# Hybrid attention and MoE kernel: low parts shared out anew, key tasks between the value tiles, sixteen modulation sums moved to the merge

## The chip, the cores and the metric

One core of a Trainium2 chip runs the whole program. The metric is the device time of one execution in microseconds (us). Engines by their names in the rows: PE is TensorE's matmuls and PEld its weight loads, DVE is VectorE, ACT is ScalarE, POOL is GpSimd, SP (SPq) is SyncE, which here issues the loads of weights. Everything is float32. Some products split both operands into a high part (fp32r, a rounded float32) and a low part, the rest, and add three fp32r matmuls.

## What is computed

Two layers over 512 tokens (256 latent ones, tiles 0 and 1, and 256 context ones, tiles 2 and 3) of width 1024. Cut to what matters here:

```python
mod = silu(c) @ ada_w[l] + ada_b[l]          # 6 x 1024 columns, for latent and for context tokens
h = modulate(rms_norm(x), shift, scale)
p = h @ w_in[l]                              # ckv+kr, kd, vd, cq, qd, gates
kv = rms_norm(p[ckv]) @ mla_w_ukv            # 8 heads: 64 key columns, 64 value columns each
q  = rms_norm(p[cq]) @ mla_w_uq              # 8 heads: 64 + 32 rotary columns
# per-head norms, gains and rotary positions (latent tokens only) on q, k, kd, qd
o_m = softmax(q k^T) v ; o_d = (softmax_1 - lam * softmax_2) vd
y = (sigmoid(g_a) * (o_m @ w_o_mla) + sigmoid(g_b) * (norm(o_d) @ w_o_diff)) @ w_out
x = x + gate * y
x = x + gate2 * grouped_moe(modulate(rms_norm(x), ...))   # 16 experts, top 2, and a shared one
```

The context rows of the second layer make keys and values only, so it has queries of two tiles.

## The kernel before

All engines run hand-ordered instruction streams, and wait for each other by counting semaphores. A layer is: norm and transposes (`hidden_t`), preparation (`prep`), attention, merge of the branches (`merge`), output projection (`out_proj`), a second norm, router, shared expert, experts, combine.

**Preparation** walks a list of tasks (`norm_tasks`), one token tile each. The early ones are ckv, cq, kd, qd (tiles 0 to 3; cq and qd in the second layer only tiles 0 and 1). Then come the value projections vd of four tiles, and then the late ones, uq (two halves a tile) and ukv (two halves a tile, whose right half of each head is the value). For each task: TensorE projects into a PSUM bank (`project`), ScalarE squares it (line 1244), VectorE sums the squares (`sums`), POOL makes the root (`roots`, lines 2056 and 2058), VectorE scales and applies the gain (`scale`), POOL rotates for latent tiles (`gains`, lines 2034 to 2039; for ckv the 32 rotary columns), TensorE transposes three tasks later (`task_t`, T_LAG = 3), ScalarE copies out (`evac_t`). VectorE and POOL take for task i: low parts due, sums or roots of task i + 1, then scale or gains of task i, in this order. Six PSUM banks go round.

**Low parts.** cq, kd, qd and vd are split products (`SPLIT`): 24 matmuls of 512 columns a tile, three for each of 8 rows of k. The 128x4096 weight is split in four pieces of 1024 columns, p = k // 2. ScalarE writes the high piece (line 1212), and VectorE (p = 0, 1) or POOL (p = 2, 3) the low one, in place of the weight (`split_low`, line 520). TensorE waits for a piece where it is first needed (`split_project`, lines 643 to 647). Pieces of the next kind are done during the tasks of this one.

**Modulation sums.** The chunks ada0 to ada11 of a layer (512 columns each) are products of a vector and a matrix, which VectorE makes as sums of weighted rows (`ada_work`, line 1548: one instruction for each k and stream, 16 a chunk in the first layer, 8 where only latent tokens are modulated). Their columns are added up over partitions by TensorE (`ada_columns`, line 587), and biased by VectorE (`ada_flush`). ADA_PREP and ADA_MERGE say which chunks are summed in which phase, PREP_STEPS and MERGE_STEPS how many instructions follow each task or half block.

**Weights** arrive in six slots: four of W, KTM (slot 4) and VS (slot 5). `layer_chunks` is the order in which SyncE issues the loads, each with its slot. A load waits until the slot's former chunk is done (`chunk_free`), and the queue is in order, so what stands behind waits too. KTM and VS serve as slots only from the end of a layer's attention on (line 1022).

**Merge** has 8 blocks b of 128 output columns. TensorE makes two gate products (48 matmuls), columns of modulation chunks that are done, and the two branch products (om, od). ScalarE makes tanh of the gates and the high part of the next block's gate weight (line 1335). VectorE makes the low parts of block b + 1 (line 1764), then the gated product j = 0 (line 1779), sums, the gated product j = 1, sums. POOL adds the two (line 2113). Gate weights g0 and g2 serve blocks 0 to 3, g1 and g3 blocks 4 to 7; these are loaded when g0 and g2 are done. The output projection (line 803) waits for POOL's last addition.

## Time and profile before

| | us |
|---|---|
| median of three runs | 1799.43 (1798.06 to 1803.52) |
| the profiled execution | 1795.63 |
| its span, first to last instruction | 1793.5 |
| TensorE busy | 1592.9 (89%) |
| VectorE, ScalarE, POOL busy | 1128.4, 806.6, 554.6 |
| mean granted TensorE clock | 0.938 |

Times in the rows below count from the span's start. A row of a timeline is: start, duration, engine, line, operation, output<-input, shape, number of instructions merged, and in brackets the engine's idle time before it with what ended it. A row of grouped instructions ends in: busy us in total, mean ns of one, idle time before. Busy shares are averages over stages with different limits; what an edit is worth is read from the stage that it touches.

### The profile page before, as it was taken

To read this page: it belongs to the slowest core of one execution; us is meant where nothing else is said; L and a number is where in the kernel's file an instruction comes from. 1 tells how busy PE (TensorE), PEld (TensorE's weight loads), DVE (VectorE), ACT (ScalarE), POOL (GpSimd) and SP (SyncE) were. 2 spreads that over 40 slices of the span, in tenths; PEclk is the share of its full clock that TensorE was granted. 3 is DMA by queue.
4 is the path that set the end of the run, shared out by engine and by line. 5 is a ranking of instruction groups with operands and counts; after the bars stand their busy time and mean duration, and the time that the engine had idled before them with its cause. 6 is when DMAs were issued, how large, how long until landed. Compare 5 with 4: busy or idle time off the path is not lost.

```text
span 1793.5 us, 20932 instructions
## 1 busy us (share of the span) xinstructions
PE 1592.9 (89%) x7058; PEld 1175.3 (66%) x7058; DVE 1128.4 (63%) x1761; ACT 806.6 (45%) x1203; POOL 554.6 (31%) x479
## 2 busy tenths in 40 slices
PE   7888899799999898999999368789889889999993
PEld 3667557567654644888887256646787658888873
DVE  5577468756741324888888456437663438888883
ACT  2321255521100203888888343135421128888883
POOL 1565530000100010444444456460000104444442
PEclk9898999999999899999999679899899899999997
DMA  9242320124260063899998444230246087999982
GB/s 392 96 188 82 123 89 1 40 102 188 94 247 35 0 274 149 315 415 402 405 405 350 171 183 188 106 124 19 94 188 258 17 335 293 386 368 386 370 327 82
DMA packets 36629, 371.52 MB, mean 207 GB/s; under 512 B 4304, under 2 KB 4432, under 8 KB 16720
## 3 DMA queue, kind: packets, MB, share of 16 engines
q1 hardware_dynamic: 32672, 356.47, 50.7%
q0 software_dynamic: 3600, 13.11, 2.0%
q8 instruction: 40, 0.66, 0.2%
q10 hardware_dynamic: 288, 1.05, 0.1%
q14 instruction: 29, 0.24, 0.0%
...
## 4 chain that ended last, share of the span: by engine, by line
PE 72%; POOL 10%; DVE 9%; DMA 3%; issue 3%; ACT 2%; SPq 0%; DVEq 0%; POOLq 0%
PE PS L921 10%; PE PS L923 10%; PE PS L922 10%; PE PS L860 5%; PE PS L803 5%; PE PS L790 4%; PE PS L629 3%; PE PS L875 2%; POOL RR L2058 2%; PE PS L778 2%; PE PS L780 2%; PE PS L779 2%; POOL W_R L520 2%; PE PS L645 2%; PE PS L706 2%
## 5 line engine op out<-in xcount | busy, mean ns | idle before, releaser
L923 PE MATMUL PS<-VS_R,HT_R 128*128 128x512 f32 x768 | 302.0, 393 | 0.0
L1383 ACT ACTIVATE VS_R<-W 128x1024 fp32r<-128x1024 f32 x256 | 265.3, 1064 | 60.1 <-PE PS L923 52.6
L2132 POOL TENSOR_TENSOR W_R<-W,VS_R 128x1024 fp32r<-128x1024 f32 x64 | 162.1, 2533 | 324.3 <-ACT VS_R L1383 324.3
L1912 DVE TENSOR_TENSOR W_R<-W,VS_R 128x1024 fp32r<-128x1024 f32 x192 | 241.6, 1299 | 31.2 <-ACT VS_R L1383 29.0
L921 PE MATMUL PS<-VS_R,OT_R 128*128 128x512 f32 x512 | 203.7, 398 | 0.0
L922 PE MATMUL PS<-W_R,OT_R 128*128 128x512 f32 x512 | 200.9, 392 | 0.0
L923 PEld LDWEIGHTS PS<-VS_R,HT_R 128*128 128x128 f32 x768 | 145.7, 190 | 31.4
L921 PE MATMUL PS<-VS_R,HT_R 128*128 128x512 f32 x256 | 104.8, 409 | 8.1 <-DVE HT_R L1939 6.7
L922 PEld LDWEIGHTS PS<-W_R,OT_R 128*128 128x128 f32 x512 | 97.1, 190 | 19.5
L921 PEld LDWEIGHTS PS<-VS_R,OT_R 128*128 128x128 f32 x512 | 97.2, 190 | 19.3
L2113 POOL TENSOR_TENSOR QT<-STG 128x512 f32<-128x512 f32 (+1 forms) x16 | 21.4, 1340 | 245.9 <-DVE STG L1779 245.9
L1244 ACT ACTIVATE STG<-PS 128x512 f32<-128x512 f32 (+2 forms) x56 | 30.6, 546 | 147.5 <-PE PS L647 103.9
L778 PE MATMUL PS<-X_R,KTD_R 128*128 128x512 f32 (+1 forms) x256 | 92.3, 361 | 3.0 <-issue 2.9
L646 PE MATMUL PS<-W_R,X_R 128*128 128x512 f32 x224 | 93.8, 419 | 0.0
L1342 ACT ACTIVATE STG<-PS 128x512 f32<-128x512 f32 (+1 forms) x32 | 15.7, 489 | 172.9 <-PE PS L780 172.9
L1287 ACT ACTIVATE STG<-PS,MB 128x512 f32<-128x512 f32 (+1 forms) x96 | 59.1, 616 | 70.3 <-DVE MB L1695 55.8
L790 PE MATMUL PS<-OT,W 128*128 128x512 f32 (+1 forms) x256 | 89.2, 503 | 0.0
L780 PE MATMUL PS<-X_R,W_R 128*128 128x512 f32 (+1 forms) x256 | 87.2, 341 | 0.0
L779 PE MATMUL PS<-HT_R,KTD_R 128*128 128x512 f32 (+1 forms) x256 | 87.1, 340 | 0.0
L860 PE MATMUL PS<-HT,W 128*128 128x512 f32 (+1 forms) x256 | 84.0, 487 | 0.0
L1912 DVE TENSOR_TENSOR QT_R<-QT,VS_R 128x1024 fp32r<-128x1024 f32 x48 | 76.4, 1618 | 5.1 <-ACT VS_R L1383 5.1
L1912 DVE TENSOR_TENSOR KTM_R<-KTM,VS_R 128x1024 fp32r<-128x1024 f32 x48 | 74.1, 1571 | 4.3 <-ACT VS_R L1383 4.3
...
## 6 DMA issues: line engine op xcount, KB each, us to landing
W<-in_moe_w_gate SPq DMA_DIRECT2D x32, 2048.0 KB, 8.3
W<-in_moe_w_up SPq DMA_DIRECT2D x32, 2048.0 KB, 13.9
QT<-in_moe_w_down SPq DMA_DIRECT2D x16, 2048.0 KB, 9.9
KTM<-in_moe_w_down SPq DMA_DIRECT2D x16, 2048.0 KB, 9.6
W<-in_ada_w SPq DMA_DIRECT2D x12, 2048.0 KB, 8.8
W<-in_w_g SPq DMA_DIRECT2D x8, 2048.0 KB, 7.5
KTM<-in_ada_w SPq DMA_DIRECT2D x6, 2048.0 KB, 7.8
VS<-in_ada_w SPq DMA_DIRECT2D x5, 2048.0 KB, 12.1
```

Source lines behind the costliest of these rows:

```text
L646: mm(ps[:, :], XHI[:, k, xs], wl[:, k, :], start=False, stop=False)
L778: mm(ps[:, 0:n], GHI[j][:, k, :], XHI[:, k, 0:n], start=(k == 0), stop=False)
L779: mm(ps[:, 0:n], GHI[j][:, k, :], XLO[:, k, 0:n], start=False, stop=False)
L780: last = mm(ps[:, 0:n], wl[:, k, :], XHI[:, k, 0:n], start=False, stop=(k == KD - 1))
L790: last = mm(ps[:, 0:n], w[:, k, b * P:(b + 1) * P], OT[:, j, k, 0:n], start=(k == 0), stop=(k == 3))
L860: last = mm(ps[:, 0:n], w[j][:, k, f * P:(f + 1) * P], HT[:, k, 0:n], start=(k == 0), stop=(k == KD - 1))
L921: mm(ps[:, :], xh[:, xs], wh[:, ws], start=first, stop=False)
L922: mm(ps[:, :], xh[:, xs], wl[:, ws], start=False, stop=False)
L923: last = mm(ps[:, :], xl[:, xs], wh[:, ws], start=False, stop=final)
L1383: fn(HIGH[p], ESLOT[3 * j + x][:, 1024 * p:1024 * (p + 1)], ACT.Copy).then_inc(e("e_high"), 1)
L1912: tt(ELOW[3 * j + x][:, cols], ESLOT[3 * j + x][:, cols], HIGH[p], ALU.subtract).then_inc(e("e_low"), 1)
L2132: gt(ELOW[3 * j + x][:, 3072:4096], ESLOT[3 * j + x][:, 3072:4096], HIGH[3], ALU.subtract).then_inc(e("e_plow"), 1)
```

## The change

Three things, and what they need.

1. The low pieces get new owners (`low_event`): POOL makes pieces 0 and 1 of cq and of kd, and in the first layer all four of kd; VectorE makes all others, so all of qd and vd. ScalarE makes the four high pieces in the first two tasks (in one task where there are two tiles), not one a task (`split_pieces`).
2. The late tasks begin with ukv, and the value tile of vd follows each pair of ukv halves (`values_after`); uq comes last. Before, the four value tiles came first, then uq, then ukv. VectorE and POOL no longer treat the boundary between early and late tasks apart.
3. In the first layer chunk ada8 moves from the preparation to the merge, 16 instructions, so the merge's blocks 0 to 7 all have 16 (before, block 7 had none). The steps in the preparation are spread anew. In both layers the slots and the order of the loads change: ada5 is loaded into VS during preparation, qd and ukv share slot 0 with ckv, and in the second layer ada11 stands ahead of g1 and g3.

The diff:

```diff
--- before.py
+++ after.py
@@ -153,18 +153,16 @@
 def layer_chunks(l):
 
 
+    prep = [(l, name, s) for name, s in (
+        ("ckv", 0), ("cq", 1), ("ada4", 2), ("kd", 3), ("ada5", 5), ("qd", 0), ("ada6", 2), ("vd", 1), ("ada7", 3), ("ukv", 0),
+        ("uq", 2), ("om", 0), ("od", 1), ("g0", 3), ("g2", 2), ("ada8", 5), ("ada9", 4), ("ada10", 5), ("ada11", 4))]
+    end = [(l, name, s) for name, s in (
+        ("out0", 5), ("out1", 3), ("back", None), ("shd", 4), ("shg", 0), ("shu", 1))]
+    gates = [(l, "g1", 3), (l, "g3", 2)]
     if l == 0:
-        order = [(0, f"ada{n}", n) for n in range(4)]
-        order += [(0, name, s) for name, s in (
-            ("ckv", 0), ("cq", 1), ("ada4", 2), ("kd", 3), ("ada5", 0), ("qd", 2), ("ada6", 1), ("vd", 0), ("ada7", 3), ("uq", 1),
-            ("ada8", 2), ("ukv", 0), ("om", 3), ("od", 2), ("g0", 1), ("g2", 0), ("ada9", 4), ("ada10", 5), ("ada11", 4))]
-        order += [(1, "ada0", 5), (0, "g1", 1), (0, "g3", 0), (1, "ada1", 4), (1, "ada2", 5), (1, "ada3", 4)]
-        order += [(0, "out0", 5), (0, "shd", 4), (0, "back", None), (0, "shg", 1), (0, "out1", 3), (0, "shu", 0)]
-        return order
-    return [(l, name, s) for name, s in (
-        ("ckv", 0), ("cq", 1), ("ada4", 2), ("kd", 3), ("ada5", 0), ("qd", 2), ("ada6", 1), ("vd", 0), ("ada7", 3), ("uq", 1),
-        ("ukv", 2), ("om", 3), ("od", 0), ("g0", 1), ("g2", 2), ("ada8", 4), ("ada9", 5), ("ada10", 4), ("g1", 1), ("g3", 2),
-        ("ada11", 5), ("out0", 5), ("shd", 4), ("back", None), ("shg", 1), ("out1", 3), ("shu", 0))]
+        return ([(0, f"ada{n}", n) for n in range(4)] + prep + [(1, "ada0", 5)] + gates +
+                [(1, "ada1", 4), (1, "ada2", 5), (1, "ada3", 4)] + end)
+    return prep + gates + end
 
 
 def mod_streams(l, n):
@@ -174,10 +172,10 @@
 
 
 
-ADA_PREP = [[(0, n) for n in range(4, 9)], [(1, n) for n in range(4, 8)]]
-ADA_MERGE = [[(0, n) for n in range(9, 12)] + [(1, n) for n in range(4)], [(1, n) for n in range(8, 12)]]
-PREP_STEPS = [[2] * 4 + [5] * 4 + [4] * 8 + [5] * 4, [2] * 4 + [4] * 2 + [2] * 4 + [4] * 2 + [0] * 4]
-MERGE_STEPS = [[8] * 14 + [0] * 2, [3] * 10 + [2] + [0] * 5]
+ADA_PREP = [[(l, n) for n in range(4, 8)] for l in range(DEPTH)]
+ADA_MERGE = [[(0, n) for n in range(8, 12)] + [(1, n) for n in range(4)], [(1, n) for n in range(8, 12)]]
+PREP_STEPS = [[1] * 4 + [5] * 4 + [2] * 8 + [6] * 4, [1] * 4 + [2] * 2 + [2] * 4 + [0] * 2 + [4] * 4]
+MERGE_STEPS = [[8] * 16, [3] * 10 + [2] + [0] * 5]
 
 
 FIRST_PE = 3 * P
@@ -194,18 +192,22 @@
 
 
 SPLIT = ("cq", "kd", "qd", "vd")
-DVE_LOWS = (0, 1)
-
-
-def split_pieces(l, i):
+
+
+def low_event(l, kind, p):
+
+    return "pool_wl" if p < {"cq": 2, "kd": 4 if l == 0 else 2}.get(kind, 0) else "dve_wl"
+
+
+def split_pieces(l, i, engine):
 
 
     nq = TILES if l < DEPTH - 1 else LTILES
     counts = (TILES, nq, TILES, nq)
     for kind, n in zip(SPLIT, counts):
         if i < n:
-            per = 4 // n
-            return [(kind, p) for p in range(per * i, per * (i + 1))]
+            when = {"act": (0, 0, 1, 1), "dve": (0, 1, 2, 3), "pool": (0, 0, 1, 2) if kind == "kd" else (0, 1, 2, 3)}[engine]
+            return [(kind, p) for p in range(4) if when[p] * n // 4 == i and (engine == "act" or low_event(l, kind, p) == engine + "_wl")]
         i -= n
     return []
 
@@ -217,9 +219,17 @@
     tasks += [("cq", t, 0) for t in range(nq)]
     tasks += [("kd", t, 0) for t in range(TILES)]
     tasks += [("qd", t, 0) for t in range(nq)]
-    late = [("uq", t, h) for t in range(nq) for h in range(2)]
-    late += [("ukv", t, h) for t in range(TILES) for h in range(2)]
+    late = [("ukv", t, h) for t in range(TILES) for h in range(2)]
+    late += [("uq", t, h) for t in range(nq) for h in range(2)]
     return tasks, late
+
+
+def values_after(l, i):
+
+
+    early, late = norm_tasks(l)
+    i -= len(early)
+    return i // 2 if 0 <= i < 2 * TILES and i % 2 else None
 
 
 def attention_units(l):
@@ -510,9 +520,6 @@
             s = ring[l, kind][0]
             return WR[:, CHUNK * s:CHUNK * (s + 1)]
 
-        def low_event(p):
-            return "dve_wl" if p in DVE_LOWS else "pool_wl"
-
         def split_low(eng, name, op, l, kind, p):
 
             after(eng, "act_wh", (l, kind, p))
@@ -641,7 +648,7 @@
                 xs = slice(t * P, (t + 1) * P)
                 for k in range(KD):
                     after(pe, "act_wh", (l, kind, k // 2))
-                    after(pe, low_event(k // 2), (l, kind, k // 2))
+                    after(pe, low_event(l, kind, k // 2), (l, kind, k // 2))
                     mm(ps[:, :], XHI[:, k, xs], wh[:, k, :], start=(k == 0), stop=False)
                     mm(ps[:, :], XHI[:, k, xs], wl[:, k, :], start=False, stop=False)
                     last = mm(ps[:, :], XLO[:, k, xs], wh[:, k, :], start=False, stop=(k == KD - 1))
@@ -668,20 +675,24 @@
                 after(pe, "dve_hT", (l, 0, KD - 2))
                 after(pe, "act_hT", (l, 0, KD - 1))
                 done = 0
+                e = len(early)
                 for i, (kind, t, half) in enumerate(tasks):
-                    if i == len(early):
-                        for tt in range(TILES):
-                            project(l, "vd", tt, 0)
-                            ada_columns(l, "prep", len(early) - 2 + tt)
-                        while done < i:
-                            task_t(l, done, tasks[done])
-                            done += 1
+                    if (kind, t, half) == ("ukv", 0, 0):
+                        after(pe, "act_T", (l, TILES - 1))
+                    if (kind, t, half) == ("uq", 0, 0):
                         after(pe, "act_T", (l, TILES + nq_of(l) - 1))
                     project(l, kind, t, half)
-                    if 2 <= i < len(early):
+                    if 2 <= i < e:
                         ada_columns(l, "prep", i - 2)
-                    elif len(early) + 2 <= i < len(early) + 4:
-                        ada_columns(l, "prep", i)
+                    elif kind == "ukv" and half and t:
+                        ada_columns(l, "prep", e + t - 1)
+                    elif kind == "ukv" and not half and t < 2:
+                        ada_columns(l, "prep", e - 2 + t)
+                    elif (kind, t, half) == ("uq", 0, 1):
+                        ada_columns(l, "prep", e + TILES - 1)
+                    tt = values_after(l, i)
+                    if tt is not None:
+                        project(l, "vd", tt, 0)
                     if i - T_LAG >= done:
                         task_t(l, done, tasks[done])
                         done += 1
@@ -1017,7 +1028,7 @@
                         sp.wait_ge(sem(f"y_gathered{t}"), 32)
                 if old is not None:
                     chunk_free(sp, *old)
-                elif s >= WSLOTS:
+                if s >= WSLOTS and name != "ada5":
 
                     after(sp, "pe_O", ("O", now, "d", nq_of(now) - 1))
                 src = source(l, name)
@@ -1223,17 +1234,8 @@
                 for i, (kind, t, half) in enumerate(tasks):
                     if kind == "ckv":
                         hidden_high(t)
-                    for piece in split_pieces(l, i):
+                    for piece in split_pieces(l, i, "act"):
                         split_high(*piece)
-                    if i == len(early):
-                        for tt in range(TILES):
-                            key = ("proj", l, "vd", tt, 0)
-                            ps = bank_read(act, key)
-                            sig(fn(VS[:, 1, tt, :], ps[:, :], ACT.Copy), "act_vd", (l, tt))
-                            last_read(key, "act_vd", (l, tt))
-                        while done < i:
-                            evac_t(done, tasks[done])
-                            done += 1
                     ps = bank_read(act, ("proj", l, kind, t, half))
                     if kind == "ukv":
                         sig(fn(VS[:, 0, t, 256 * half:256 * (half + 1)].rearrange("p (h d) -> p h d", h=4),
@@ -1242,6 +1244,12 @@
                         after(act, "dve_ss", (l, i - 2))
                     n = {"ckv": OFF_KD, "uq": 384}.get(kind, 512)
                     sig(fn(SQ[i % 2][:, 0:n], ps[:, 0:n], ACT.Square), "act_sq", (l, i))
+                    tt = values_after(l, i)
+                    if tt is not None:
+                        key = ("proj", l, "vd", tt, 0)
+                        ps = bank_read(act, key)
+                        sig(fn(VS[:, 1, tt, :], ps[:, :], ACT.Copy), "act_vd", (l, tt))
+                        last_read(key, "act_vd", (l, tt))
                     if i - T_LAG >= done:
                         evac_t(done, tasks[done])
                         done += 1
@@ -1529,7 +1537,7 @@
 
             def ada_work(l, phase, step):
 
-                for earlier in range(step // 2 * 2 if phase == "merge" else step - 1):
+                for earlier in range(step // 2 * 2 if phase == "merge" else step - (step < len(norm_tasks(l)[0]))):
                     for done in ada_share(l, phase, earlier)[1]:
                         ada_flush(*done)
                 for l, n, k, s in ada_share(l, phase, step)[0]:
@@ -1653,22 +1661,18 @@
 
                 sums(0)
                 for i in range(len(tasks)):
-                    for kind, p in split_pieces(l, i):
-                        if p in DVE_LOWS:
-                            split_low(dve, "dve_wl", tt, l, kind, p)
+                    for piece in split_pieces(l, i, "dve"):
+                        split_low(dve, "dve_wl", tt, l, *piece)
                     if tasks[i][0] == "ckv":
                         hidden_low(tasks[i][1])
-                    if i + 1 < len(tasks) and i + 1 != len(early):
+                    if i + 1 < len(tasks):
                         sums(i + 1)
                     scale(i)
-                    if i == len(early) + 4:
+                    if i == len(early) + 2 * TILES + 2:
                         ada_flush(*ADA_PREP[l][-1])
-                    if i < len(early):
-                        ada_work(l, "prep", i)
-                    if i + 1 == len(early):
-                        for tt_ in range(TILES):
-                            ada_work(l, "prep", len(early) + tt_)
-                        sums(i + 1)
+                    step = i if i < len(early) else values_after(l, i)
+                    if step is not None:
+                        ada_work(l, "prep", step if i < len(early) else len(early) + step)
 
             def gate_diagonals(l, which):
                 m0 = 16 if which == 0 else 40
@@ -2091,14 +2095,11 @@
 
                 roots(0)
                 for i in range(len(tasks)):
-                    for kind, p in split_pieces(l, i):
-                        if p not in DVE_LOWS:
-                            split_low(pool, "pool_wl", gt, l, kind, p)
-                    if i + 1 < len(tasks) and i + 1 != len(early):
+                    for piece in split_pieces(l, i, "pool"):
+                        split_low(pool, "pool_wl", gt, l, *piece)
+                    if i + 1 < len(tasks):
                         roots(i + 1)
                     gains(i)
-                    if i + 1 == len(early):
-                        roots(i + 1)
 
             def attention(l):
                 for t in range(nq_of(l)):
```

## Rows read from the trace of the kernel before

**Rows 1.** The page, part 4: the chain that ended last, by engine.
```profile
PE 72%; POOL 10%; DVE 9%; DMA 3%; issue 3%; ACT 2%; SPq 0%; DVEq 0%; POOLq 0%
```

**Rows 2.** Line 645, what its engine's idle time ended with: us, times.
```profile
  POOL W_R L520: 37.7, 13
```

**Rows 3.** Groups of instructions by shape, whole span, low parts in preparation.
```profile
L520 POOL TENSOR_TENSOR W_R<-W,QT_R 128x1024 fp32r<-128x1024 f32 x8 | 21.2, 2663 | 0.0
L520 DVE TENSOR_TENSOR W_R<-W,KTM_R 128x1024 fp32r<-128x1024 f32 x8 | 10.7, 1333 | 0.0
```

**Rows 4.** Timeline of TensorE, first cq tile of layer 0.
```profile
68.16 0.77 PE L645 MATMUL PS<-KTM_R,X_R 128*128 128x512 f32 x1 [4.99 <-POOL W_R L520]
```

**Rows 5.** Timeline of POOL, early tasks of layer 0.
```profile
54.90 2.24 POOL L2069 TENSOR_TENSOR KR<-KR,CST 128x32 f32<-128x32 f32 x1
...
60.93 0.46 POOL L2056 TENSOR_SCALAR RR<-SS 128x1 f32<-128x1 f32 x2
...
69.52 2.35 POOL L520 TENSOR_TENSOR W_R<-W,KTM_R 128x1024 fp32r<-128x1024 f32 x1
```

**Rows 6.** Timeline of ScalarE: first cq tile, last qd tiles of layers 0, 1.
```profile
74.95 0.60 ACT L1244 ACTIVATE STG<-PS 128x512 f32<-128x512 f32 x1 [12.84 <-PE PS L647]
...
157.69 0.60 ACT L1244 ACTIVATE STG<-PS 128x512 f32<-128x512 f32 x1 [5.55 <-PE PS L647]
...
1132.76 0.60 ACT L1244 ACTIVATE STG<-PS 128x512 f32<-128x512 f32 x1 [3.01 <-PE PS L647]
```

**Rows 7.** The chain in order of time: start, us; attention's first matmuls, both layers.
```profile
246.16 5.40 PE PS L706 x8
...
1212.06 3.78 PE PS L706 x4
```

**Rows 8.** Timeline of VectorE: modulation sums alone, and beside POOL's low part.
```profile
83.04 3.39 DVE L1548 SCALAR_TENSOR_TENSOR STG<-W,CS,STG 128x512 f32<-128x512 f32 x5
...
88.75 4.20 DVE L1548 SCALAR_TENSOR_TENSOR STG<-W,CS,STG 128x512 f32<-128x512 f32 x3
```

**Rows 9.** DMA issues of SyncE: KB each, us from issue to landing.
```profile
W<-in_mla_w_ukv SPq DMA_DIRECT2D x1, 1024.0 KB, 4.9
...
KTM<-in_ada_w SPq DMA_DIRECT2D x1, 2048.0 KB, 7.7
VS<-in_ada_w SPq DMA_DIRECT2D x1, 2048.0 KB, 12.1
```

**Rows 10.** Stretches of 2 us: busy by engine; third number from the end: granted clock.
```profile
455.00:457.00 2.00, 2.00 (x11) 2.00 (x11) 2.00 (x2) 0.00 (x0) 0.00 (x0) 0.50 0.83 180
...
461.00:463.00 2.00, 2.00 (x5) 0.87 (x4) 0.00 (x0) 0.00 (x0) 0.00 (x0) 0.85 0.23 98
```

**Rows 11.** Timeline of POOL: second and sixth root of uq, layer 0.
```profile
195.90 0.47 POOL L2056 TENSOR_SCALAR RR<-SS 128x4 f32<-128x4 f32 x2 [0.38 <-DVE SS L1606]
...
215.65 0.47 POOL L2056 TENSOR_SCALAR RR<-SS 128x4 f32<-128x4 f32 x2
```

**Rows 12.** Timelines of four engines, merge of layer 0, blocks 2 to 4.
```profile
424.40 6.41 DVE L1548 SCALAR_TENSOR_TENSOR RT<-KTM,CS,RT 128x512 f32<-128x512 f32 x8
...
427.15 5.77 SPq L1029 DMA_DIRECT2D W<-in_w_g  x2
...
440.00 1.06 ACT L1335 ACTIVATE KTD_R<-W 128x1024 fp32r<-128x1024 f32 x1 [4.01 <-DMA W<-in_w_g]
...
454.86 3.55 PE L587 MATMUL PS<-CST,RT 128*128 128x1 f32 x16 [2.73 <-DVE RT L1548]
```

**Rows 13.** Timelines of VectorE and TensorE, end of the merge of layer 0.
```profile
522.45 0.69 DVE L1779 SCALAR_TENSOR_TENSOR STG<-STG,PS 128x512 f32<-128x512 f32 x1 [7.11 <-PE PS L790]
...
527.93 27.73 PE L803 MATMUL PS<-VS,QT 128*128 128x512 f32 x64 [2.20 <-POOL QT L2113]
```

**Rows 14.** Timelines of VectorE and SyncE, merge of layer 1, blocks 2 and 3.
```profile
1317.13 0.96 DVE L1545 TENSOR_SCALAR RT<-KTM,CS 128x512 f32<-128x512 f32 x1
...
1317.99 3.21 SPq L1029 DMA_DIRECT2D W<-in_w_g  x2
```

## The prediction

> **What bounds the kernel now.** I read the page's chain first: TensorE carries 72% of it, POOL 10% and VectorE 9% [rows 1]. So an edit pays only where TensorE stands idle, or runs at its lower clock because it stood idle. Next I read TensorE's own waits at the split projections: 37.7 us in 13 waits end with a low part that POOL delivers [rows 2]. POOL needs 2.66 us for a piece of low part, VectorE 1.33 us [rows 3]. The first of these waits is 4.99 us long [rows 4]. POOL's timeline shows why: its third and fourth piece stand behind the rotary work of two tiles, and the fourth ends at 69.52 + 2.35 = 71.87 us [rows 5]. The clock comes on top. After an idle time of 2.73 us at 454.86 [rows 12] the granted clock is 0.50 of full (1.2 instead of 2.4 GHz), and it comes back between 461 and 463 us [rows 10]: some 6.5 us at half speed, 3.2 us lost. After an idle time of 2.20 us [rows 13] nothing of the kind is seen. I count 3.2 us for each new idle time above 2.7 us.
>
> **Early tiles (ckv, cq, kd, qd), layer 0.** Before, the last qd tile is read at 157.69 us [rows 6]. I replay the queues with the change.
> - First cq tile. POOL now has pieces 0 and 1. It does its first root until 52.7, piece 0 until 55.1, the second root until 56.4, the first rotary (54.90 to 60.93 before, 5.9 us [rows 5]) until 62.3, piece 1 until 64.7. TensorE idles about 3 us. VectorE's piece 3 follows its scaling of tile 2, which needs POOL's third root (65.9): it is ready at 68.5. The tile ends at 72 instead of 74.9. With less time at half clock that is 3.3 us.
> - The first modulation chunk is finished two tasks later, so its columns leave the gap ahead of kd: 2.5 us, and the next chunk's leave no new one.
> - First qd tile. POOL's two pieces behind two diff-key rotaries go to VectorE. Its piece 3 waits for the scaling of kd tile 2 and is ready some 5.5 us after the last kd tile; TensorE needs it after 4.1 us. Idle 1 to 2 us, where it was about 9: 6.5 us, and 1.3 us of clock after it.
> - Price: all four kd pieces are POOL's in layer 0. Beside POOL's low part three modulation sums take 4.20 us where five alone take 3.39 us [rows 8], so a piece costs VectorE up to 2.2 us. Cover: VectorE's work per cq tile is 4.8 us against TensorE's 5.7 us, and it catches up in kd. I take 0.7 us.
> Sum 13.6 - 0.7 = **12.9 us**. The Trainium skill (GPSIMD Engine Reference, Specifications) says POOL shares SBUF interfaces with VectorE and contends with its instructions of two SBUF inputs; taken at its worst, with both additional pieces beside sums and nothing to cover them, the term would be 13.6 - 4.4 = 9.2 us.
>
> **Early tiles, layer 1.** The last qd tile is read at 1132.76 us [rows 6]. In the same way: first cq tile 5.0 us and 0.8 us of clock, first kd tile (two pieces each) 1.5 us, first qd tile 6.8 us, then 0.5 us of clock, less 0.5 us of contention: **14.1 us**.
>
> **Late tasks.** Attention starts at 246.16 and at 1212.06 us [rows 7], that is 88.5 and 79.3 us after the reads just named. What the change makes of it:
> - The key weights ukv go into the slot of qd and are needed right behind the last qd tile. Their load can only be issued when that tile is done, and takes 4.9 us [rows 9]. No work covers it but one transpose: 4.5 us idle and 3.2 us of clock, in each layer. Before, vd stood there, with its waits for POOL's pieces; these waits go, as all vd pieces are VectorE's and have 10 us more.
> - Then keys and values alternate: two halves of ukv (1.72 us), two transposes (0.44) and one value tile (5.46) make 9.8 us, all TensorE's. POOL's key work of 1.6 us a half hides below it.
> - Columns that follow a key tile now wait for sums which VectorE does behind that tile: 1.5 us in layer 0, 3 us and 3.2 us of clock in layer 1.
> - The uq tasks end the phase, bound by POOL: from the second root at 195.90 to the sixth at 215.65 [rows 11] it is 4.9 us a rotated task. Its second root starts at 9.4 us after the first uq matmul (6.4 before), behind six modulation sums.
> From the last qd tile on I get 144.7 + 4.5 + 12.6 + 32.5 + 39.2 = 233.5 us for layer 0 and 81.2 us for the whole phase in layer 1. So the late phase costs 0.3 to 1 us in layer 0 and 1.9 us in layer 1; I take 1.0 and 1.9. Since neither was seen in this order, bounds are -5 us (all columns hidden) and +6 us for each layer.
> Preparation: 12.9 + 14.1 - 2.9 = **24.1 us gained**.
>
> **Merge, layer 0.** Sixteen more sums of 0.68 us. Inside blocks 0 to 6 the number per block is as before. Two places pay.
> - SyncE's queue. In front of the load of g1 stands that of the next layer's ada0, which now waits for ada10, and this is summed one block later: VectorE ends there at 424.40 + 6.41 = 430.8 us, where g1 went out at 427.15 [rows 12]. Worse, three 2 MB loads then stand in line: alone one lands in 7.7 us, behind another in 12.1 us from nearly the same issue [rows 9], 4.8 us each. g3 lands at 430.8 + 7.7 + 9.6 = 448.1 instead of 440.0, where ScalarE takes it [rows 12]. VectorE's low part, its sums and the columns on TensorE at 454.86 follow [rows 12]: **8.1 us**.
> - The end. Block 7 had no sums. Now eight stand between VectorE's two gated products, of which the first is at 522.45 and the second ends in POOL's last addition, for which the output projection waits [rows 13]. Eight sums and the product take 5.4 us, the block's matmuls 3.4: 2.0 us, and the idle time of 2.20 us becomes 4.2, so 3.2 us of clock. **5.2 us**; 2 if the clock holds.
> **Merge, layer 1.** ada11 now goes ahead of g1 in the queue. Its slot is free when ada9 is summed, at 1317.13; g1 went out at 1317.99 [rows 14]. It goes out no later but lands 4.3 us later, and so does g3, on which the chain hangs: **4.3 us**. Nothing below zero is in sight for these three: no wait ahead of g1 is taken away.
>
> **Sum.** 24.1 gained, 17.6 lost: 6.5 us. The profiled execution took 1795.63 us (span 1793.5), 3.8 us below the median of the three runs, 1799.43. I set the difference against the median: **1793 us**.
>
> **Rivals.**
> - *The loads in the merge hide.* If g1 and g3 need not wait (VectorE sums ada10 faster, or the transfers share the engines without harm to the one in front), 12.4 us come back: 1780.5 us. For it: TensorE has 8 us of other matmuls in block 3. Against it: before the change it already idles 2.73 us behind g3.
> - *VectorE becomes the bound.* It gets 1.33 us pieces for POOL's, but each stands behind a scaling that needs POOL's root. If these come 2 us later than I replay, the first cq, kd and qd tiles wait beyond 2.7 us and the clock falls too: 5 us at four places, 20 us, and 1813 us, slower. It decides from 1.7 us of delay on at each place. For it: VectorE's stretched sums [rows 8]. Against it: in cq and kd VectorE now has fewer sums.
> - *The late phase gives back more.* Uncovered ukv loads, late columns and a POOL chain with TensorE at half clock beside it cost 5 us more in all: 1798 us, no change.
> - That the change doesn't take work from POOL isn't possible in layer 1 and the qd and vd pieces; only kd of layer 0 goes the other way.
>
> **Chances.** Forecast 0.52 (own range 1786 to 1801), loads hidden 0.17, late phase 0.14, VectorE 0.17. About 0.3%, 5.4 us, is what a measurement of this kernel can tell from no change. The forecast lies near that border: I give 0.31 of its 0.52 to faster. Faster 0.31 + 0.17 = 0.48, within 0.35, slower 0.17. The range reaches to the hidden loads below and a part of the way to the VectorE case above, 1779 to 1807.
>
> **What would show it.** TensorE's waits for POOL's low part fall from 37.7 to below 12 us. The last qd tile is read near 145 us, attention starts near 234 us. A gap of 4 to 5 us ends with the DMA of ukv in each layer. ScalarE takes g3 some 17 us after VectorE's sums of block 2, and the output projection starts 4 us behind the last merge matmul. It is wrong if the gap at g1 is missing, or if a wait for VectorE's low part of over 3 us stands at the first tiles.

## Result, and the profile after

The changed kernel takes **1803.45 us** (median of 20 executions, 1795.19 to 1808.08); the kernel before took 1799.57 us beside it. The ratio is **1.002**, interval 1.0011 to 1.0028: 4 us slower, where 1793 us was forecast. Twelve more executions on another chip gave 1801.35 us, ratio 1.001 (0.9996 to 1.0024). So the sign of the forecast was wrong, while the time lies in its range. Both differences (3.9 and 1.0 us) are smaller than the 5.4 us that the prediction itself took for no change, to which it gave 0.35. The profiled execution has a span of 1796.1 us against 1793.5.

The page's chain by engine, after [rows 1]:

```profile
PE 76%; DVE 10%; POOL 4%; DMA 4%; issue 3%; ACT 2%; SPq 0%; DVEq 0%; POOLq 0%
```

POOL has gone from 10% of the chain to 4%, and the total is no less. TensorE's waits over the whole span (us in all, times, longest), after [rows 2]:

```profile
PE PS L789 <- issue: 12.0, 3, 7.0
...
PE PS L636 <- DMA W<-in_mla_w_ukv: 7.9, 2, 4.3
...
PE PS L652 <- DVE W_R L527: 7.1, 5, 2.3
...
PE PS L814 <- POOL QT L2114: 6.1, 2, 4.7
...
PE PS L652 <- POOL W_R L527: 2.8, 3, 1.4
```

And two rows of the same view before the change (L778 is L789 after, L803 is L814):

```profile
PE PS L803 <- POOL QT L2113: 3.6, 2, 2.2
...
PE PS L778 <- issue: 2.9, 2, 2.6
```

The 37.7 us of waiting for low parts are 9.9 us, most of them now for VectorE's. One wait is new, for ukv (L636), and two have grown: at the gates from 2.9 to 12.0 us, ahead of the output projection from 3.6 to 6.1 us.

Now the same moments as before, in order. Low parts by shape, last column but one the mean in ns, after [rows 3]:

```profile
L527 DVE TENSOR_TENSOR W_R<-W,KTM_R 128x1024 fp32r<-128x1024 f32 x12 | 16.1, 1342 | 0.0
L527 POOL TENSOR_TENSOR W_R<-W,QT_R 128x1024 fp32r<-128x1024 f32 x6 | 14.7, 2468 | 0.0
...
L527 POOL TENSOR_TENSOR W_R<-W,KTM_R 128x1024 fp32r<-128x1024 f32 x4 | 11.4, 2862 | 0.0
```

ScalarE's timeline after: last qd tile of both layers [rows 6] and g3's arrival [rows 12].

```profile
139.06 0.60 ACT L1246 ACTIVATE STG<-PS 128x512 f32<-128x512 f32 x1 [4.85 <-PE PS L654]
...
434.57 1.06 ACT L1343 ACTIVATE KTD_R<-W 128x1024 fp32r<-128x1024 f32 x1 [3.33 <-DMA W<-in_w_g]
...
1123.72 0.60 ACT L1246 ACTIVATE STG<-PS 128x512 f32<-128x512 f32 x1 [4.84 <-PE PS L654]
```

The chain in order of time, after: attention's start in both layers [rows 7].

```profile
232.01 5.51 PE PS L717 x8
...
1207.43 5.91 PE PS L717 x8
```

SyncE's timeline after, merge of layer 0 [rows 12]: chunk ada0 of layer 1, then both gates.

```profile
417.15 0.33 SPq L1040 DMA_DIRECT2D VS<-in_ada_w  x1
417.52 1.71 SPq L1040 DMA_DIRECT2D W<-in_w_g  x2
```

VectorE's timeline after, end of that merge [rows 13]. The eight sums (4.06 us and what is around them) stand between the two gated products at 517.09 and 522.54.

```profile
517.09 0.69 DVE L1783 SCALAR_TENSOR_TENSOR STG<-STG,PS 128x512 f32<-128x512 f32 x1 [7.11 <-PE PS L801]
...
518.56 4.06 DVE L1556 SCALAR_TENSOR_TENSOR RT<-KTM,CS,RT 128x512 f32<-128x512 f32 x6
522.54 0.68 DVE L1783 SCALAR_TENSOR_TENSOR STG<-STG,PS 128x512 f32<-128x512 f32 x1
```

TensorE's timeline after: ukv; merge [rows 12]; projection [rows 13]; router (L828, L836) and shared expert (L871).

```profile
143.80 3.53 PE L636 MATMUL PS<-W,OT 128*128 128x512 f32 x4 [4.34 <-DMA W<-in_mla_w_ukv]
...
432.19 0.77 PE L789 MATMUL PS<-X_R,KTD_R 128*128 128x512 f32 x1 [4.66 <-issue]
449.43 2.35 PE L594 MATMUL PS<-CST,RT 128*128 128x1 f32 x16 [3.77 <-DVE RT L1556]
...
525.05 16.06 PE L814 MATMUL PS<-VS,QT 128*128 128x512 f32 x32 [4.67 <-POOL QT L2114]
...
596.45 12.85 PE L828 MATMUL PS<-CST,HT 128*128 128x16 f32 x64 [1.24 <-ACT HT L1189]
609.14 6.33 PE L836 MATMUL PS<-CST,HT 128*128 128x128 f32 x32
...
632.51 16.93 PE L871 MATMUL PS<-HT,W 128*128 128x512 f32 x32
```

And the last three before the change, from the same view; the prediction uses none of these rows:

```profile
594.63 10.62 PE L817 MATMUL PS<-CST,HT 128*128 128x16 f32 x64 [1.27 <-ACT HT L1178]
605.09 5.28 PE L825 MATMUL PS<-CST,HT 128*128 128x128 f32 x32
...
626.99 13.98 PE L860 MATMUL PS<-HT,W 128*128 128x512 f32 x32
```

The same 64, 32 and 32 matmuls take 2.2, 1.0 and 2.9 us more. Stretches of 4 us say why (third number from the end: granted clock). After:

```profile
608.00:612.00 4.00, 4.00 (x21) 4.00 (x21) 2.13 (x9) 1.44 (x4) 0.00 (x0) 0.50 0.00 0
612.00:616.00 4.00, 4.00 (x22) 3.70 (x21) 3.42 (x22) 3.23 (x6) 0.00 (x0) 0.68 0.01 4
...
632.00:636.00 4.00, 4.00 (x8) 2.00 (x8) 2.88 (x14) 0.00 (x0) 0.89 (x1) 0.50 0.00 0
```

Before:

```profile
608.00:612.00 4.00, 4.00 (x25) 3.04 (x24) 3.42 (x21) 3.08 (x6) 0.00 (x0) 0.95 0.02 4
...
632.00:636.00 4.00, 4.00 (x10) 1.71 (x9) 1.19 (x6) 0.60 (x1) 2.86 (x3) 1.00 0.91 357
```

The granted clock is at its lower level, 1.2 GHz ("half clock" below), from about 598 us on in both kernels, but comes back some 6 us later in the router (within 612 to 616 us in place of 608 to 612), and it falls once more at 632 us, with no more idle time there.

The table has the lengths of the stages, each from TensorE's first matmul of one to its first of the next (ckv L636, attention L717, merge L789, projection L814, router L828, shared expert L871, experts L904), worked out from TensorE's timeline. In the head is the number of profiles of each kernel; the first value is from the first profile, in brackets stands the second (for after the furthest of the other two).

| us | before (2) | after (3) | gates first (2) | gates, 112 sums (2) | gates, ukv (2) |
|---|---|---|---|---|---|
| preparation, layer 0 | 201.7 (199.4) | 189.0 (to 190.4) | 187.5 (191.8) | 195.5 (195.4) | 185.4 (184.9) |
| merge, layer 0 | 163.4 (163.6) | 174.2 (to 174.5) | 166.2 (165.6) | 165.7 (166.1) | 166.0 (167.4) |
| projection | 66.7 (66.7) | 71.4 (71.0) | 72.8 (72.8) | 66.8 (67.1) | 72.9 (71.4) |
| router | 15.6 (15.6) | 18.9 (18.9) | 17.2 (17.2) | 15.6 (15.6) | 17.2 (18.9) |
| shared expert | 93.9 (93.9) | 97.2 (97.2) | 93.9 (93.9) | 93.9 (93.9) | 93.9 (97.2) |
| experts | 343.3 (343.2) | 341.2 (341.1) | 343.1 (343.0) | 343.5 (343.6) | 343.1 (341.2) |
| preparation, layer 1 | 164.7 (164.7) | 153.7 (154.2) | 156.8 (154.1) | 154.2 (154.1) | 151.1 (154.2) |
| merge, layer 1 | 89.7 (91.5) | 95.8 (95.6) | 90.1 (89.8) | 89.8 (89.9) | 91.5 (89.7) |

From the first profiles of before and after: 23.7 us gained in the two preparations, 1.4 at the start; lost 10.8 and 6.1 in the merges, 4.7 in the projection, 6.6 in router and shared expert, of which the experts give back 2.1, and 1.6 in small pieces elsewhere (attention and behind the merge of layer 1). That makes the 2.6 us between the spans.

### The profile page after: what moved, and what is told of

Same layout as the page of the kernel before. It is cut to its first block, busy times and chain, and to the rows that moved or that the text cites. A ratio compares the mean times of both kernels' runs of the same rounds, so it can differ in the third digit from the quotient of the medians.

```text
span 1796.1 us, 20928 instructions
## 1 busy us (share of the span) xinstructions
PE 1597.3 (89%) x7058; PEld 1176.5 (66%) x7058; DVE 1122.3 (62%) x1767; ACT 805.8 (45%) x1203; POOL 540.8 (30%) x473
## 4 chain that ended last, share of the span: by engine, by line
PE 76%; DVE 10%; POOL 4%; DMA 4%; issue 3%; ACT 2%; SPq 0%; DVEq 0%; POOLq 0%
PE PS L932 10%; PE PS L934 10%; PE PS L933 10%; PE PS L871 5%; PE PS L814 5%; PE PS L801 4%; PE PS L636 3%; PE PS L652 3%; PE PS L654 3%; PE PS L653 3%; PE PS L886 2%; PE PS L789 2%; PE PS L790 2%; PE PS L791 2%; PE PS L743 2%
## 5 line engine op out<-in xcount | busy, mean ns | idle before, releaser
L789 PE MATMUL PS<-X_R,KTD_R 128*128 128x512 f32 (+1 forms) x256 | 93.0, 363 | 12.1 <-issue 12.0
L653 PE MATMUL PS<-W_R,X_R 128*128 128x512 f32 x224 | 88.5, 395 | 0.0
L871 PE MATMUL PS<-HT,W 128*128 128x512 f32 (+1 forms) x256 | 87.2, 501 | 0.0
L636 PE MATMUL PS<-W,OT 128*128 128x384 f32 (+1 forms) x160 | 72.2, 592 | 13.5 <-DMA W<-in_mla_w_ukv 7.9
L1768 DVE TENSOR_TENSOR W_R<-W,KTD_R 128x1024 fp32r<-128x1024 f32 x32 | 38.8, 1221 | 71.2 <-ACT KTD_R L1343 71.1
```

What stands on the lines that cost most here:

```text
L636: last = mm(ps[:, 0:n], src[:, k, t * P:(t + 1) * P], w[:, k, n0:n0 + n], start=(k == 0), stop=(k == kk - 1))
L653: mm(ps[:, :], XHI[:, k, xs], wl[:, k, :], start=False, stop=False)
L789: mm(ps[:, 0:n], GHI[j][:, k, :], XHI[:, k, 0:n], start=(k == 0), stop=False)
L871: last = mm(ps[:, 0:n], w[j][:, k, f * P:(f + 1) * P], HT[:, k, 0:n], start=(k == 0), stop=(k == KD - 1))
```

## Experiments

My theory at the start: three terms of the change lose time, the late gates in both layers, the sums at the merge's end, and ukv's load; each can be taken away alone. The rival for the 6.6 us in router and shared expert was chance. For the losses behind the merge, the sum of the four stages from projection to experts is the best measure, as they trade with each other: 519.4 us in both profiles of before, 528.3 to 528.7 in the three of after.

**The gates first.** Only the order of loads.

```diff
-        return (... + prep + [(1, "ada0", 5)] + gates +
+        return (... + prep + gates + [(1, "ada0", 5)] +
                 [(1, "ada1", 4), ...] + end)
-    return prep + gates + end
+    return prep[:-1] + gates + prep[-1:] + end
```

> The changed kernel with one difference: the loads of the gate weights g1 and g3 stand ahead of the next modulation chunk in SP's queue, in both layers (ahead of layer 1's ada0 in layer 0, ahead of ada11 in layer 1). Nothing else moves. My theory, the queue cost: the difference of the two traces puts the late gates at 8.2 us in layer 0 (matmuls at 449.4 us after the block that waits) and 4.5 us in layer 1, so this gives back 12.7 us: 1803.5 - 12.7 = 1791 us, 8 us faster than the kernel before, and the wait of 7.0 us of TensorE ahead of its gate matmuls is gone from both layers. Rival one, the gates are late because of their transfers and not because of their place: 2 us or less, 1801 to 1803. Rival two, the 7.5 us that the changed kernel loses in layer 0's router and shared expert at half clock follow from where the merge ends: then they come back too, 1783 to 1785, and the half-clock stretches at 600 to 612 and 632 to 640 us are gone from the trace.

Measured: 1786.31 us, ratio 0.9916 (0.989 to 0.9942). ScalarE takes g3 at 428.77 us, and the wait of 4.66 us is gone:

```profile
423.07 1.06 ACT L1343 ACTIVATE KTD_R<-W 128x1024 fp32r<-128x1024 f32 x1 [7.00 <-DMA W<-in_w_g]
428.77 1.06 ACT L1343 ACTIVATE KTD_R<-W 128x1024 fp32r<-128x1024 f32 x1 [4.16 <-DMA W<-in_w_g]
```

The merges are 8 and 5.7 us shorter, and the shared expert is back at 93.9 us. The gain is 15 to 17 us by the medians, more than the 12.7 of the queue alone, and rival one falls. Rival two holds for the shared expert only: the router keeps 1.6 us of its loss, the projection takes 1.4 us more, and the four stages together come to 527.0 us, 1.7 less than after. Without this one mistake of order the change would have been 0.8% faster than the kernel before. A second profile, to see which stage lengths belong to the kernel:

> The kernel with the gates ahead and 128 sums, a second profile. If sums at the end of the merge make the router long by themselves, it takes 17.2 us or more again and output projection to router 71 to 73 us; if not, 15.6 us is seen here once.

It has 72.8, 17.2 and 93.9 us again: the router's 17.2 us stay even with the gates in time.

**Nine sums a step.** On top of the gates first:

```diff
-MERGE_STEPS = [[8] * 16, ...
+MERGE_STEPS = [[9] * 14 + [2, 0], ...
```

> The kernel with the gates ahead and one difference more: layer 0's 128 modulation sums of the merge are dealt 9 to each of the first 14 steps, 2 to the fifteenth and none to the last, in place of 8 to each of the 16, so that the last block has its gated products almost alone. My theory, the price of the end of the merge: 2.5 us of waiting for POOL's product ahead of the output projection and 3 to 4 us of half clock behind it, so 5.2 us less than the kernel with the gates ahead alone: 1786 us. Rival: nine sums a step in the middle blocks put VectorE behind there and cost up to 14 x 0.35 us, half of it hidden: 1789 to 1792, no gain. The reader of the trace sees which: the wait of 4.67 us ahead of the output projection either falls under 2.5 us or the waits in the middle of the merge grow.

Measured: 1792.79 us, ratio 0.9958 (0.9942 to 0.9974). That is 6.5 us slower than the gates first alone. The time is about the rival's (1789 to 1792), but the cause is not its own, the length of the sums. VectorE's waits over the whole span have a row that the gates first alone don't have:

```profile
DVE RT L1553 <- PE PS L594: 40.2, 7, 10.2
```

A chunk is 16 sums. With nine a step its last sum no longer falls on the end of a block, so VectorE reaches the next chunk (L1553 is its first sum) while TensorE has not yet made the columns of the chunk that used the same buffer. It stands idle 40.2 us for that, and its later work slips, until TensorE waits in three places of the merge:

```profile
470.66 0.47 PE L789 MATMUL PS<-X_R,KTD_R 128*128 128x512 f32 x1 [2.16 <-issue]
493.97 0.53 PE L789 MATMUL PS<-X_R,KTD_R 128*128 128x512 f32 x1 [3.49 <-issue]
...
521.02 3.54 PE L594 MATMUL PS<-CST,RT 128*128 128x1 f32 x16 [5.67 <-DVE RT L1556]
```

**ukv in kd's slot.**

```diff
-        ... ("vd", 1), ("ada7", 3), ("ukv", 0),
-        ("uq", 2), ("om", 0), ("od", 1), ("g0", 3), ...
+        ... ("vd", 1), ("ukv", 3), ("ada7", 0),
+        ("uq", 2), ("om", 3), ("od", 1), ("g0", 0), ...
-    gates = [(l, "g1", 3), (l, "g3", 2)]
+    gates = [(l, "g1", 0), (l, "g3", 2)]
```

> The changed kernel with one difference: the weights ukv of the key and value up-projection go into the slot that kd has left, and their load stands ahead of ada7, so that it can start when kd's tiles are done and not when qd's are; later chunks change slots to fit (om after ukv, g0 after ada7, g1 after g0). My theory: TensorE's 4.3 us of waiting for ukv, measured twice (7.9 us in all with the first of 128 rows), goes, with the half clock that follows it, 3.2 us in each layer: 2 x 7.5 = 15 us at most, 8 us if the clock stays as it is: 1788 to 1795 us. Rival one: the time ahead of the late phase is set by VectorE's transposes and evictions of qd, and another wait comes where the load's was: 1800 to 1804. Rival two: the load of 2 MB beside the vd and qd ones makes those late: slower than the changed kernel, up to 1808.

Measured: 1796.36 us, ratio 0.9987 (0.9974 to 1.0001), 5 to 7 us less than the changed kernel. The waits for ukv are gone. Layer 0's preparation is 4.6 to 6 us shorter (184.4 us), layer 1's is not (154.4): there a wait of 2.1 us ahead of the value tiles (L652) and a longer one for POOL's key work (L666, 4.2 against 3.8 us) take its place. Rival one holds for layer 1, my theory for layer 0.

**All three.**

> All three edits at once: gates ahead, 9 sums in 14 steps, ukv in kd's slot. My theory, where each is a term of its own: 12.7 + 5.2 + 8 to 15 us less than the changed kernel, so 1771 to 1778 us, 1.2 to 1.6% faster than the kernel before. Rival: part of the gains overlap, because the clock falls elsewhere once the waits are gone: then the sum is short by 5 us or more, 1780 to 1790, and the windows by stage show half clock in stretches where the changed kernel has none.

Measured: 1789.56 us, ratio 0.9948 (0.9929 to 0.9966). It misses my sum, and its time is the rival's. The nine sums a step are in it, which alone cost 6.5 us where I had counted a gain of 5.2. Without them, gates and ukv alone:

> The changed kernel with the gates ahead and with ukv in kd's slot, its sums as they are (8 in each of 16 steps). My theory: the terms are independent; the gates are worth 17 us by the medians, ukv's place 7 us: 1803.4 - 17 - 7 = 1779 us, 1.1% faster than the kernel before. Rival: what ukv saves is given back as half clock or as a wait in the late phase, as in layer 1 of the run with ukv early alone, where the preparation took 154.4 us against 153.7: 1784 to 1788 us.

Measured: **1777.78 us, ratio 0.9878 (0.9856 to 0.9899)**, near my sum of the two terms (1779). Once more, on another chip:

> The kernel with the gates ahead and ukv in kd's slot again, beside the others of this chip: 1778 us, ratio 0.988, with the output projection to the router at 71 to 73 us. A ratio over 0.991 would make its gain over the kernel with the gates ahead alone a matter of the chip.

Measured: 1781.33 us, ratio 0.9896 (0.9877 to 0.9916). This is the fastest version of the study, 1.0 to 1.2% faster than the kernel before, and 8 to 12 us faster than the same with nine sums a step. Its two profiles differ in the router and shared expert (table), so the lengths at half clock are not fixed by the program alone.

**The low parts as before.** Undoes the new assignment only.

```diff
-    return "pool_wl" if p < {"cq": 2, ...}.get(kind, 0) else "dve_wl"
+    return "dve_wl" if p < 2 else "pool_wl"
```

> The changed kernel with the assignment of the low parts as in the kernel before: VectorE makes parts 0 and 1, POOL parts 2 and 3, of all four pieces. Order of tasks, places of the value tiles and of the sums, and the loads stay as changed. My theory: TensorE's waits for low parts fell from 37.7 us to 9.9 us in all by this part alone, so up to 28 us come back, less what the value tiles between the ukv tiles hide: 1803 + 20 = 1823 us, between 1818 and 1830, with the last qd tile near 155 us in layer 0 in place of 139. Rival: the waits fell because the value tiles and fewer sums in the early phase leave VectorE and POOL free earlier; then the assignment alone is worth 8 us or less: 1803 to 1811 us, and the waits for POOL stay under 20 us.

Measured: 1828.83 us, ratio 1.0146 (1.0125 to 1.0168), 25 to 28 us over the changed kernel. Layer 0's preparation takes 204.5 us and layer 1's 170.2, that is 15.5 and 16.5 us more, and the wait is back:

```profile
PE PS L652 <- POOL W_R L527: 22.3, 9, 4.8
```

The rival falls. The assignment carries more than the whole gain of the preparation; the other changes there cost some 3 and 5.5 us net (204.5 and 170.2 against 201.7 and 164.7).

**The sums back in the preparation.** The gates first, and chunk ada8's 16 sums in layer 0's preparation:

```diff
-ADA_PREP = [[(l, n) for n in range(4, 8)] for l in range(DEPTH)]
+ADA_PREP = [[(0, n) for n in range(4, 9)], [(1, n) for n in range(4, 8)]]
-PREP_STEPS = [[1] * 4 + [5] * 4 + [2] * 8 + [6] * 4, ...
-MERGE_STEPS = [[8] * 16, ...
+PREP_STEPS = [[2] * 4 + [5] * 8 + [4] * 8, ...
+MERGE_STEPS = [[8] * 14 + [0] * 2, ...
```

> The kernel with the gates ahead (1786.3 us) and one difference more: the 16 sums of modulation chunk 8 stand in the preparation of layer 0 again, so that the merge has 112 sums, 8 in each of 14 steps and none in the last two, as in the kernel before; chunk 8's load has a slot between ada7 and uq. My theory, the sums at the end of the merge are the reason of the wait of 4.7 us for POOL's product ahead of the output projection: it falls to 2.2 us as in the kernel before, with 1 to 3 us of half clock behind it, while 16 sums (11 us of VectorE) in the preparation lie beside matmuls: 1781 to 1784 us. Rival: VectorE is what the late phase waits for, then these 16 sums are paid there: 1787 to 1795 us, with the attention of layer 0 starting 4 us or more later than at 231.3.

Measured: 1784.22 us, ratio 0.9915 (0.9896 to 0.9934), the same as the gates first alone. Both were right: attention starts 240.3 us after the span's start in place of 231.3 (238.7 in place of 235.3 in the second profiles), and projection, router and shared expert together are 7.6 us shorter; with the experts they come to 519.8 us in place of 527.0. By the medians the sums cost about the same in either place. The second profile:

> The kernel with the gates ahead and 112 sums in the merge, a second profile. If the 15.6 and 93.9 us of its first belong to every kernel without sums at the end of the merge (the kernel before twice, this one, the one with all three edits), they come again, with 66.8 us from output projection to router.

It has 67.1, 15.6 and 93.9 us: as forecast. With ukv's new place as well, and the sums dealt late:

> The kernel with the gates ahead and ukv in kd's slot (1777.8 us), with the 16 sums of chunk 8 back in layer 0's preparation, but dealt late: 1, 5, 3 and 8 sums in steps of the four kinds, chunk 8 loaded into ada6's slot and uq into ada7's; merge with 8 sums in 14 steps. My theory: the end of the merge gains 8 us as in the earlier pair (output projection to shared expert 82.4 us in place of 90.1), and the sums, which delayed layer 0's attention by 8 us when they stood in the early steps, cost 4 us or less in the late ones: 1772 to 1776 us. Rival: VectorE has no room in the late steps either, 8 us or more are paid there: 1778 to 1783 us.

Measured: 1793.17 us, ratio 0.9968 (0.9955 to 0.998), 12 to 15 us slower than without ada8's sums. Layer 0's preparation took 202.1 us against 184.9 and 185.4, some 17 us for 16 sums that last 10.9 us in all: the rival's case and more. TensorE waits 5.4 and 4.4 us for sums ahead of its columns, where it waited 3.0 and 1.4 us, and 4.5 us for POOL at a transpose; the rest of the 17 us is not taken apart, and the slots of ada8 and uq moved too. TensorE's timeline there:

```profile
176.79 3.54 PE L599 MATMUL PS<-CST,OT 128*128 128x1 f32 x16 [5.42 <-DVE OT L1561]
```

Its projection, router and shared expert took 66.8, 15.6 and 93.9 us. The profiled execution (span 1781.0 us) is 10 us shorter than the median one, so its stages don't hold the whole loss.

**Is the half clock chance?** Unchanged kernels again:

> The changed kernel as it is, on the chip of these runs and with a second profile. It tells how far the half-clock stretches of layer 0's router and shared expert (600 to 612 and 632 to 640 us in the first profile, 7.5 us in all against the kernel before) belong to the kernel: my theory is that the router's stretch stays, because it follows the idle time of 5 us behind the output projection, which every trace here has, and where the clock comes back by 592 us only in the trace of before; and that the second stretch of 3.3 us comes and goes from run to run. The router stage (from output projection to router, and router to shared expert) then takes 71 and 17 to 19 us again, the shared expert 94 or 97 us. Rival: all of it is chance, and this profile shows 67, 16 and 94 us. Time 1803 us, as before 1799.

> The kernel before, again, for a second profile: if its stages of 66.7, 15.6 and 93.9 us from output projection to the experts are its own and no chance, they come again within 1 us; by the rival, that the clock's stretches fall at random, they would show a value of the changed kernel (71, 18.9 or 97.2) in at least one place. Time 1800 us, ratio 1.000.

> The changed kernel, a third profile, for the stages from the router to the experts of layer 0. If their length belongs to the kernel, as its first two profiles say, the router takes 18.9 us and the shared expert 97.2 us again; if it is chance, as the two profiles of the kernel with gates and ukv early say (17.2 and 93.9, then 18.9 and 97.2), one of them differs.

Measured: 1801.35 us; 1800.21 us, ratio 1.0003 (0.9994 to 1.0011); 1802.08 us in one execution. The three profiles of after have 71.0 to 71.4, 18.9 and 97.2 us, the two of before 66.7, 15.6 and 93.9. Chance falls as the cause for these two kernels, and so does my idea that the shared expert's stretch comes and goes: the lengths come with the kernel.

**A longer wait alone.** The kernel before, its last sum formed three times:

```diff
                     after(pool, "dve_mg", (l, b, 1))
+                    for _ in range(2 if (l, b) == (0, KD - 1) else 0):
+                        link(gt(YT[:, b, 0:n], MY[b % 2][0][:, 0:n], MY[b % 2][1][:, 0:n], ALU.add))
```

> The kernel before, with one difference: POOL forms its last sum YT of layer 0's merge three times in place of once (the same values, so nothing is left out). POOL has 15.8 us idle ahead of it, so nothing else is late; TensorE's wait ahead of the output projection grows from 2.2 us to about 4.7 us, as in the changed kernel, with no sum, load or task moved. My theory: this wait alone brings the whole loss that the changed kernel shows from there on, since its two profiles take 71 us from output projection to router, 18.9 to the shared expert and 97.2 to the experts, against 66.7, 15.6 and 93.9: 11.3 us, less 2 us that the experts give back. So 1800 + 9 = 1809 us, and the stage lengths of the changed kernel appear. Rival one: the wait costs itself and 3 us of half clock in the projection behind it, and the router's and shared expert's losses have another cause: 1803 to 1806 us, router and shared expert at 15.6 and 93.9. Rival two: the clock stays, 2.5 us: 1802.5 us.

Measured: 1803.19 us, ratio 1.0021 (1.0011 to 1.0032). TensorE's timeline of this kernel:

```profile
531.11 30.71 PE L803 MATMUL PS<-VS,QT 128*128 128x512 f32 x64 [4.88 <-POOL QT L2115]
...
601.29 10.07 PE L817 MATMUL PS<-CST,HT 128*128 128x16 f32 x64 [1.24 <-ACT HT L1178]
616.88 13.90 PE L860 MATMUL PS<-HT,W 128*128 128x512 f32 x32
```

The wait is there, and the first 64 matmuls of the projection take 30.71 us against 27.73 [rows 13]: 3.0 us more, at half clock. But router and shared expert keep 15.6 and 93.9 us. Rival one was right. Its second profile:

> The kernel before with its last sum formed three times, a second profile. Its first had 70.2 us from output projection to router, and 15.6 and 93.9 behind it. If a wait of 4.9 us never lengthens router and shared expert, the same comes again; if it does so by chance, 17.2 or 18.9, and 93.9 or 97.2.

67.9, 15.6 and 93.9 us, 1800.5 us. So 2.7 us of wait and 1 to 3.5 us of clock are the price of the wait, and the rest of what the changed kernel loses has another cause.

**Which of the last steps.** Gates first and 112 sums, the last eight moved:

```diff
-MERGE_STEPS = [[8] * 14 + [0] * 2, ...
+MERGE_STEPS = [[8] * 13 + [0, 0, 8], ...
```

The second of the two has `[8] * 13 + [0, 8, 0]`.

> The kernel with the gates ahead and 112 sums in the merge (1784 us), with the last 8 of them in the sixteenth step in place of the fourteenth: behind both of VectorE's last gated products, so that TensorE's wait ahead of the output projection stays 2.2 us, but with the 16 small column matmuls (1.84 us) inside the projection, as in the changed kernel. If these columns inside the projection lengthen the half clock behind it, output projection to router takes 71 us or more, the router 17.2 or 18.9, and the time is 1789 to 1792 us. If not, 68.6 us (1.8 more for the columns), 15.6 and 93.9, and the time is 1784 to 1786 us.

Measured: 1793.75 us, ratio 0.9959 (0.9946 to 0.9972).

> The same kernel with its last 8 sums in the fifteenth step: between VectorE's two last gated products, so that POOL's product is late and TensorE waits 4.7 us ahead of the output projection, and its columns stand ahead of the projection and not in it. If the wait with these sums lengthens the half clock behind the projection, 71 us or more to the router, which takes 17.2, and 1791 to 1794 us. If only columns inside the projection do that, this one is like the kernel before with its last sum formed three times: merge 2.5 us longer, 68 to 70 us to the router, 15.6 and 93.9, and 1788 to 1790 us.

Measured: 1793.65 us, ratio 0.996 (0.9947 to 0.9974). TensorE's timeline, last step:

```profile
525.22 15.70 PE L819 MATMUL PS<-VS,QT 128*128 128x512 f32 x32 [2.63 <-POOL QT L2119]
540.75 1.84 PE L599 MATMUL PS<-CST,RT 128*128 128x1 f32 x16
...
596.37 12.69 PE L833 MATMUL PS<-CST,HT 128*128 128x16 f32 x64 [1.21 <-ACT HT L1194]
```

Step before:

```profile
526.03 3.41 PE L599 MATMUL PS<-CST,RT 128*128 128x1 f32 x16 [2.80 <-DVE RT L1561]
529.30 29.54 PE L819 MATMUL PS<-VS,QT 128*128 128x512 f32 x64
...
599.96 12.61 PE L833 MATMUL PS<-CST,HT 128*128 128x16 f32 x64 [1.21 <-ACT HT L1194]
```

By the medians both are 9.5 us slower than with these eight sums one or two steps earlier, and both have 71, 18.9 and 95.6 us. Neither reading of mine, columns in the projection or the wait with its sums, tells them apart, and the wait of 4.7 us that I expected in the second is 2.80 us ahead of the columns and 0.9 behind them. What is shown is the place: eight sums (5.4 us of VectorE) behind the fourteenth step cost 9.5 us, though TensorE idles 2.6 to 2.8 us ahead of the projection, where it idled 2.2.

A rival that I had not named are the loads of the shared expert's weights, which wait for the last chunk's slot: in the changed kernel they go out 4.5 to 5.3 us behind the projection's first matmul, in the kernel before ahead of it. Two traces speak against it. Where the run with gates, ukv and ada8's sums in the preparation (router 15.6 us) issues the first of them 3.2 us ahead of the projection (526.69 against 529.88 us), the one with the sums in the step before (18.9 us) does so 3.3 us ahead (525.96 against 529.30 us).

Over all: 13 profiles of nine kernels with the last modulation chunk finished behind the fourteenth step have a router of 17.2 or 18.9 us; seven profiles of four kernels with it finished there have 15.6. The four stages together come to 524.9 to 528.8 us in the first group; in the second to 519.4 to 520.1 us, and to 523.5 and 520.5 us with the longer wait.

## Why the prediction missed

By its own steps, in the first profiles:

- **What bounds the kernel** held. The waits for POOL's low part fell from 37.7 to 2.8 us, those for all low parts to 9.9, and undoing the assignment alone cost 25 to 28 us.
- **Early tiles**: larger than said. From the first ckv matmul to the last qd tile it is 113.3 to 96.1 us, 17.2 us gained (12.9 said), and 15.4 us in layer 1 (14.1 said). VectorE's pieces take 1342 ns against 1333 [rows 3]. The Trainium skill (GPSIMD Engine Reference, Specifications) has POOL and VectorE share SBUF interfaces and contend where VectorE's instruction has two SBUF inputs; my estimate of that case at its worst was 9.2 us gained. The trace gives 17.2, so that worst case doesn't occur here.
- **Late tasks**: dearer than said. From the last qd tile to attention it is 93.0 us against 88.5, and 83.7 against 79.3: 4.5 and 4.4 us lost, where I had 1.0 and 1.9, both within the bound of 6 us. The gap for ukv was there (4.34 us in layer 0, 3.60 us in layer 1). What I undersized were the columns behind key tiles: waits of 3.0 and 1.4 us in layer 0, where I had 1.5, and of 3.1 and 2.0 us in layer 1, where I had 3. (The terms 12.6 and 32.5 us of layer 0's sum stand there without rows and can't be compared one by one.) The preparation gained 23.7 us where 24.1 was said; that this fits so well is luck, because these two misses cancel.
- **SyncE's queue, layer 0**: g3 is taken 17.4 us after SyncE's issue of ada0 (434.57 - 417.15), which VectorE's sums of block 2 release, as said; set against attention's start, TensorE's columns come 8.7 us later than before (449.43 - 232.01 against 454.86 - 246.16), 8.2 us net of attention's own 0.5; 8.1 was said.
- **SyncE's queue, layer 1**: right. The idle time ahead of the gates grew from 2.64 to 7.04 us, 4.4 us, where 4.3 was said. The stage lost 6.1 us between the first profiles; the other 1.7 us are half clock (granted clock 0.50 at 1340 to 1344 us, 0.72 in the same stretch before), and they differ between executions: the second profile of before has 0.50 there too and a merge of 91.5 us, 4.1 to 4.3 us below after's.
- **The end of the merge is the step that failed.** I had 2.0 us of wait and 3.2 us of clock, 5.2. The wait was right (4.67 against 2.20 us), and the clock up to the router nearly so: that stage is 4.7 us longer, of which 1.8 are columns that I had forgotten in the projection. Of the 2.9 us left, 2.2 are right behind the wait (the first 32 matmuls take 16.06 us; before, 64 took 27.73, so 13.87 for 32). What was missing: half clock in the router and shared expert, 6.6 us, 70 us behind the edit in code that nobody touched. With 2.1 us given back in the experts the term measured 2.6 + 4.7 + 6.6 - 2.1 = 11.8 us. The prediction counts 3.2 us of clock for each new idle time and looks no further than the stretch behind it. The pairs of runs bear the size out: 9.5 us for eight sums, 7.6 us in the profile of 128 against 112. Of the sum of the four stages, which is 9.3 us above before's, 7.2 go with the sums (527.0 us with the gates first, 519.8 with 112 sums as well) and 1.7 at most with the late gates: gates and ukv, with the gates in time, has 527.1 and 528.8 us in its two profiles.
- **Sum**: between the first profiles, 6.6 us more at the merge's end and 1.8 us in layer 1's merge, which differ between executions, are 8.4 of the 9.1 us by which the difference of spans (+2.6 in place of -6.5) was missed.
- **Rivals**: loads hidden didn't occur (both waits are there). VectorE didn't become the bound in the early tiles: its longest low-part wait is 2.3 us. The late phase did give back more, 6 us in all, the size of that rival, but the early tiles paid for it.

The run of the gates first shows that the queue's price was low in the end as well: 15 to 17 us came back by the medians. In the first profiles 13.7 us of it are in the two merges, 3.3 in the shared expert and 1.7 in the router, while the projection and the experts took 3.3 us more.

**Open**: why sums behind the fourteenth step lengthen the half clock 70 us later. The runs exclude chance between executions for before and after, and a longer wait as the sole cause, and speak against the late loads; they don't give the mechanism. The traces narrow it down: in the seven profiles with a router of 15.6 us the clock falls 3.3 to 4.1 us behind the router's first matmul, in the 13 others 1.1 to 1.6 us. The fall comes earlier and the return later.
